# Decoder layer on 8 cores: queries, outputs and running sums of the dilated attention kept by residue of 16

## The diff under test

The queries of the second mixer are stored by residue of 16 within each 512 positions: column 32 r + m of a tile holds position 16 m + r. Output banks and running sums of these pairs have the same order; the tables of dilations 1 and 4 have their columns permuted to it. Reading order is restored where `oT` is written. Keys and values stay as they were, as does the first mixer. The copy of the queries reads its bank with a step of 16, the copy into `acc32` writes runs of 32, the multiplication into `oT` writes with a step of 16.

```diff
+def kept_queries(row, r, at, n):
+    if r == 1:
+        tile = row[:, at // TT * TT:at // TT * TT + TT].rearrange("p (r b m) -> p b r m", r=16, m=8)
+        first = at % TT // 128
+        return tile[:, first:first + n // 128]
+    if r == 4:
+        return row[:, at // TT * TT:at // TT * TT + TT].rearrange("p (s r m) -> p r s m", s=4, r=4)[:, at % TT]
+    return row[:, at // 2048 * 2048:at // 2048 * 2048 + 2048].rearrange("p (t r m) -> p r t m", r=16, m=32)[:, at % 2048]
...
-            part = acc32[:, h, 2048 * n:2048 * n + 2048].rearrange("p (i r) -> p r i", r=16)
-            return part[:, 4 * c:4 * c + 4, :]
+            part = acc32[:, h, 2048 * n:2048 * n + 2048].rearrange("p (t r m) -> p r t m", r=16, m=32)
+            return part[:, 4 * c:4 * c + 4]
+
+        def by_residue(v):
+
+            return v.rearrange("p (m r) -> p r m", r=16)
...
                                 kk = bqk[p % 2][rows, 1, ks:ks + r * 127 + 1:r]
-                                qq = bqk[p % 2][rows, 0, qs:qs + r * (nq - 1) + 1:r]
+                                qq = kept_queries(bqk[p % 2][rows, 0, :], r, qs, nq)
...
-                                mm = pe.matmul(pall[h * 64:h * 64 + 64, out_bank(g) + what, o0:o0 + ostep * (nq - 1) + 1:ostep],
-                                               lhsT=w, rhs=pt[i % NPT][:, h, col0:col0 + nq], start=i == first and n == 0,
+                                out = pall[h * 64:h * 64 + 64, out_bank(g) + what, :]
+                                prob = pt[i % NPT][:, h, col0:col0 + nq]
+                                if p < 4:
+                                    out = out[:, o0:o0 + nq]
+                                elif r == 16:
+                                    out = out[:, 128 * o0:128 * o0 + nq]
+                                else:
+                                    out = kept_queries(out, r, o0, nq)
+                                mm = pe.matmul(out, lhsT=w, rhs=prob, start=i == first and n == 0,
                                                stop=i == last and n == len(parts) - 1)
...
-                        dst = bqk[0][:, 0, t * TT:(t + 1) * TT]
+                        dst = bqk[0][:, 0, t * TT:(t + 1) * TT].rearrange("p (r m) -> p r m", r=16)
+                        src = by_residue(src)
...
-                    dve.tensor_copy(out=bqk[p % 2][:, i % 2, t * TT:(t + 1) * TT],
-                                    in_=pall[:, SLOT_BANK[("Q", i)], :]).then_inc(qk_done, 1)
+                    dst, src = bqk[p % 2][:, i % 2, t * TT:(t + 1) * TT], pall[:, SLOT_BANK[("Q", i)], :]
+                    if i % 2 == 0:
+                        dst, src = dst.rearrange("p (r m) -> p r m", r=16), by_residue(src)
+                    dve.tensor_copy(out=dst, in_=src).then_inc(qk_done, 1)
...
-                    dve.tensor_tensor(out=oT[n % 4][:], in0=src, in1=rec[n % 2][:], op=ALU.mult).then_inc(oT_done, 1)
+                    dst, by = oT[n % 4][:, :], rec[n % 2][:, :]
+                    if GROUPS[i][1] == "b":
+                        dst = by_residue(dst)
+                        src = src.rearrange("p (r m) -> p r m", r=16)
+                        by = by.rearrange("p (r m) -> p r m", r=16)
+                    dve.tensor_tensor(out=dst, in0=src, in1=by, op=ALU.mult).then_inc(oT_done, 1)
...
-                et[:, 4 + j * 3 + pi, h, 0:256] = tab(2.0 ** (-(head + 1)) * r, 128)
+                et[:, 4 + j * 3 + pi, h, 0:256] = tab(2.0 ** (-(head + 1)) * r, 128)[:, _order(r)]
```

More of the change, by code:

```diff
@@ L36, in score_parts @@
     if r == 1 and k == 0:
-        return [(b, b, 256, 0, 4 * t, 0, 1), (b + 256, b + 256, 256, 256, 4 * t + 2, 256, 1)]
+        return [(b, b, 256, 0, 4 * t, 0), (b + 256, b + 256, 256, 256, 4 * t + 2, 256)]
     if r == 1:
-        out = [(b + 128, b + 128, 256, 128, 4 * t + 1, 128, 1), (b + 384, b + 384, 128, 384, 4 * t + 3, 384, 1)]
-        return [(b - 128, b, 128, 0, 4 * t - 1, 0, 1)] * (t > 0) + out
+        out = [(b + 128, b + 128, 256, 128, 4 * t + 1, 128), (b + 384, b + 384, 128, 384, 4 * t + 3, 384)]
+        return [(b - 128, b, 128, 0, 4 * t - 1, 0)] * (t > 0) + out
     if r == 16:
@@ L45, in score_parts @@
         rhos = range(4 * c, 4 * c + 4)
-        return [(rho, rho, 128, 128 * i, rho, i if r == 4 else 128 * i, 4 if r == 4 else 1) for i, rho in enumerate(rhos)]
+        return [(rho, rho, 128, 128 * i, rho, i) for i, rho in enumerate(rhos)]
     out = []
@@ L49, in score_parts @@
         rho = 4 * c + 2 * k + i
-        o0, ostep = (rho, 4) if r == 4 else (128 * (2 * k + i), 1)
-        out += [(b - span + rho, b + rho, 128, 256 * i, per * (t - 1) + rho, o0, ostep),
-                (b + rho, b + rho, 128, 256 * i + 128, per * t + rho, o0, ostep)]
-    return out
+        out += [(b - span + rho, b + rho, 128, 256 * i, per * (t - 1) + rho, 2 * k + i),
+                (b + rho, b + rho, 128, 256 * i + 128, per * t + rho, 2 * k + i)]
+    return out
+def kept_queries(row, r, at, n):
[6 more added lines that the diff above has]
+    return row[:, at // 2048 * 2048:at // 2048 * 2048 + 2048].rearrange("p (t r m) -> p r t m", r=16, m=32)[:, at % 2048]
 def attention_units():
@@ L568, in _ @@
                     slot_free(("S", i))
-                    for ks, qs, nq, col0, _vb, _o0, _ostep in score_parts(r, t, c, k):
+                    for ks, qs, nq, col0, _vb, _o0 in score_parts(r, t, c, k):
                         for h in range(2):
@@ L575, in _ @@
                                 kk = bqk[p % 2][rows, 1, ks:ks + r * 127 + 1:r]
-                                qq = bqk[p % 2][rows, 0, qs:qs + r * (nq - 1) + 1:r]
-                            mm = pe.matmul(pall[:, SLOT_BANK[("S", i)] + h, col0:col0 + nq], lhsT=kk, rhs=qq, start=True, stop=True)
+                                qq = kept_queries(bqk[p % 2][rows, 0, :], r, qs, nq)
+                            out = pall[:, SLOT_BANK[("S", i)] + h, col0:col0 + nq]
+                            mm = pe.matmul(out, lhsT=kk, rhs=qq, start=True, stop=True)
                     mm.then_inc(score_mm, 1)
@@ L603, in _ @@
                     parts = score_parts(r, t, c, k)
-                    for n, (_ks, _qs, nq, col0, vb, o0, ostep) in enumerate(parts):
+                    for n, (_ks, _qs, nq, col0, vb, o0) in enumerate(parts):
                         for what in range(2):
@@ L732, in _ @@
                         act.wait_ge(sum_done, 8 * (GROUPS[i][0] - 4))
-                    act.activation(out=acc_of(i, 1), in_=pall[:, out_bank(i) + 1, :].rearrange("p (r i) -> p r i", r=4),
+                    act.activation(out=acc_of(i, 1), in_=pall[:, out_bank(i) + 1, :].rearrange("p (r t m) -> p r t m", r=4, m=32),
                                    func=AF.Copy).then_inc(r16_act, 1)
@@ L880, in _ @@
                             dve.wait_ge(sum_done, 8 * (p - 4))
-                        dve.tensor_copy(out=acc_of(i, 0), in_=pall[:, out_bank(i), :].rearrange("p (r i) -> p r i", r=4)
+                        dve.tensor_copy(out=acc_of(i, 0), in_=pall[:, out_bank(i), :].rearrange("p (r t m) -> p r t m", r=4, m=32)
                                         ).then_inc(r16_dve, 1)
@@ L1197, in _perm_a, with _order @@
     return np.array(idx)
+def _order(r):
+    n = np.arange(256)
+    if r == 1:
+        return n // 128 * 128 + 16 * (n % 8) + n % 128 // 8
+    if r == 4:
+        return n // 128 * 128 + 4 * (n % 32) + n % 128 // 32
+    return n
 def _etab():
```

## What the kernel has to compute

```python
B_PATTERNS = ((128, 1), (512, 4), (2048, 16))

def mixer_b(qb, kb, vb):
    ...
    for (w, r) in B_PATTERNS:
        Lr = S // r
        qr = q.reshape(Bn, B_HEADS, Lr, r, HEAD_DIM).swapaxes(2, 3)[:, :, :, None]
        kr = k.reshape(Bn, B_HEADS, Lr, r, HEAD_DIM).swapaxes(2, 3)
        vr = v.reshape(Bn, B_HEADS, Lr, r, HEAD_DIM).swapaxes(2, 3)
        o, lse = banded_attention(qr, kr, vr, slope, w // r, r)
        outs.append(o[:, :, :, 0].swapaxes(2, 3).reshape(Bn, B_HEADS, S, HEAD_DIM))
        lses.append(lse[:, :, :, 0].swapaxes(2, 3).reshape(Bn, B_HEADS, S))
    wts = jax.nn.softmax(jnp.stack(lses, 0), axis=0)
    o = jnp.sum(wts[..., None] * jnp.stack(outs, 0).astype(jnp.float32), axis=0)
    return o.astype(qb.dtype).transpose(0, 2, 1, 3).reshape(Bn, S, B_W)
```

## Where the time went without the edit

| | |
|---|---|
| time, median of 3 runs | 1720.64 us (1720.59 to 1725.7) |
| profiled execution: span of its slowest core | 1725.3 us |
| spans of the 8 cores | 1708.4 to 1725.3 us |
| TensorE busy | 1609.0 us (93%) |
| VectorE busy | 1096.8 us (64%) |
| ScalarE busy | 805.1 us (47%) |
| GpSimd busy | 664.3 us (39%) |

### One profiled run, no edit

How to read it: one execution, slowest core, us unless ns; L and a number is a source line. 1 busy time by engine, 2 the same in 40 slices (tenths; PEclk the granted TensorE clock), 3 DMA queues, 4 the chain that set the end, 5 groups by cost and what they waited for, 6 DMA issues and landing times.

```text
span 1725.3 us, 33555 instructions; the slowest of 8 cores (1708.4 to 1725.3 us)
## 1 busy us (share of the span) xinstructions
PE 1609.0 (93%) x10873; PEld 795.6 (46%) x11056; DVE 1096.8 (64%) x1665; ACT 805.1 (47%) x1063; POOL 664.3 (39%) x971
## 2 busy tenths in 40 slices
PE   3899998989999967999999999999999999999996
PEld 1445454555545534444444444444444444444443
DVE  0344445665666767794794794794794794794773
ACT  0355556665666845551541541542542542542450
POOL 1000000000000225375475575575565565565534
PEclk9899999999999788999999999999999999999999
DMA  9567867877685442971531531541541541531421
GB/s 143 104 139 130 165 136 174 185 153 176 161 190 126 157 147 57 261 212 46 208 125 59 197 133 50 199 144 50 196 147 50 196 135 62 195 100 64 155 74 49
DMA packets 100107, 235.08 MB, mean 136 GB/s; under 512 B 22368, under 2 KB 70624, under 8 KB 84448
## 3 DMA queue, kind: packets, MB, share of 16 engines
q1 hardware_dynamic: 72448, 199.37, 34.9%
q0 software_dynamic: 27488, 33.56, 14.5%
HBM read 228.70 MB, written 49.28 MB: 161 GB/s over the span
## 4 chain that ended last, share of the span: by engine, by line
PE 77%; DMA 8%; issue 6%; DVE 4%; POOL 3%; ACT 2%; SPq 1%; DVEq 0%; ACTq 0%; POOLq 0%
PE pall L641 29%; PE pall L662 16%; PE pall L510 6%; PE pall L608 6%; PE pall L542 5%; PE pall L557 5%; PE pall L577 4%; DMA sb_tabA<-etab 3%; PE pall L537 3%; DMA sb_wo<-w_o 2%; POOL sb_xr L967 1%; DMA sb_xb<-x_d 1%; DVE sb_pt L871 1%; DMA sb_wu<-wup_d 1%; PE pall L532 1%
## 5 line engine op out<-in xcount | busy, mean ns | idle before, releaser
L641 PE MATMUL pall<-sb_hT,sb_wu 128*128 128x512 bf16 x2746 | 618.3, 380 | 8.5 <-DMA sb_wu<-wup_d 3.1
L641 PEld LDWEIGHTS pall<-sb_hT,sb_wu 128*128 128x128 bf16 x2816 | 274.7, 98 | 333.0 <-issue 7.2
L778 ACT ACTIVATE sb_ys<-pall,sb_cst 128x512 f32<-128x512 f32 x352 | 254.2, 773 | 305.5 <-PE pall L641 283.9
L718 ACT ACTIVATE sb_pt<-pall 128x1024 bf16<-128x1024 f32 (+1 forms) x236 | 238.4, 1016 | 189.6 <-PE pall L577 187.6
L662 PE MATMUL pall<-sb_wd,sb_gT 128*128 128x512 bf16 x1383 | 303.9, 379 | 1.4
L1033 POOL TENSOR_TENSOR sb_gT<-sb_ys 128x512 bf16<-128x512 f32 x176 | 191.9, 1091 | 128.6 <-ACT sb_ys L758 128.6
L662 PEld LDWEIGHTS pall<-sb_wd,sb_gT 128*128 128x128 bf16 x1408 | 136.6, 98 | 163.9 <-issue 2.8
L916 DVE SCALAR_TENSOR_TENSOR sb_ys<-pall,sb_cst,sb_ys 128x512 f32<-128x512 f32 x176 | 131.3, 746 | 79.4 <-ACT sb_ys L778 78.5
L758 ACT ACTIVATE sb_ys<-sb_ys 128x512 f32<-128x512 f32 x176 | 110.6, 629 | 128.5 <-POOL sb_ys L1045 126.7
L967 POOL TENSOR_TENSOR sb_xr<-sb_xr,sb_gb 128x1024 f32<-128x1024 f32 x64 | 151.3, 2363 | 43.5 <-DVE sb_xr L818 43.0
L608 PE MATMUL pall<-sb_pt,sb_ones 128*64 128x128 bf16 (+1 forms) x1488 | 163.4, 277 | 0.0
(11 more groups left out here) (75 smaller groups left out, 1524.0 us busy)
## 6 DMA issues: line engine op xcount, KB each, us to landing
sb_wu<-wup_d SPq DMA_DIRECT2D x88, 1024.0 KB, 5.0
sb_xb<-x_d SPq DMA_DIRECT2D x24, 1024.0 KB, 7.8
sb_xr<-x SPq DMA_DIRECT2D x32, 512.0 KB, 6.0
y<-sb_xr SPq DMA_DIRECT2D x31, 512.0 KB, 2.7
wup_d<-w_up POOLq DMA_DIRECT2D x11, 1024.0 KB, 22.2
sb_xb<-xT POOLq DMA_DIRECT2D x8, 1024.0 KB, 16.1
x_d<-sb_xb SPq DMA_DIRECT2D x8, 1024.0 KB, 5.5
accT_d<-sb_oT SPq DMA_DIRECT2D x64, 128.0 KB, 5.8
```

The lines of the kernel that those rows point to most:

```text
L641: mm = pe.matmul(pall[:, pair_banks(u)[half], :], lhsT=wu[k % NWU][:, kc, off + half * 128:off + half * 128 + 128], rhs=hT[t % 2][:, kc, : ...
L718: act.activation(out=pt[i % NPT][:, :, lo:512], in_=pall[:, SLOT_BANK[("S", i)]:SLOT_BANK[("S", i)] + 2, lo:512], func=AF.Exp, scale=0.125 ...
L778: act.activation(out=ys[n % NY][:, half, 0:TT], in_=pall[:, pair_banks(PAIRS_T * t + i)[half], :], func=AF.Identity, scale=col(C_CW + cc * ...
```

## A guess before measuring

TensorE was taken to bound pairs 4 to 7, busy 93% of some 325 us. Of 40 + 36 = 76 us saved there about half was to arrive: 1720.6 - 40 = 1681 us, 8 times in 10 within 1655 to 1709.

## Measured

Change in run time: +0.2%.

The changed kernel takes 1726.78 us against 1722.71 us (medians of 20 runs each); the ratio is 1.002, 95% interval 1.001 to 1.0029, so it is 0.1 to 0.3% slower. TensorE's work fell by 59 us, and nothing of it arrived. These are the page's first lines of the changed kernel (busy us, share of the span, instructions).

The account below looks back on a forecast made before the run.

Parts of the forecast that it names:

- TensorE's saving: Score and value matmuls, pairs 4 to 7: runs of 32 cost what neighbours do, 76 us less TensorE work.
- The fear that the keys, which stay stepped, or the runs of 8 would eat this up: Matmuls, pairs 4 to 7: stepped keys may keep part of 36 us; runs of 8 might cost 43 us more.
- VectorE gets it back: 32 stepped stores of normalised output offset the cheaper running-sum stores (1038 to 691 ns); VectorE stays near 68%, 222 us.
- The step of half: Pairs 4 to 7: with three engines nearly equally loaded and two score slots, about half of 76 us arrives, 40 us.
- The way to the other side: Dilation 1's runs of 8 cost 43 us more, stepped keys hold scores, 25 us won: 1739 us; slower had chance 0.05.
- Other terms: Running-sum copies fall from 1038 ns to 691 on VectorE and ScalarE; stepped query and key copies perhaps cost some back.

## Looking back

### Why the prediction was wrong

It forecast 1681 us, 40 us less than before; measured were 1726.78 us against 1722.71, ratio 1.002 (1.001 to 1.0029).

**TensorE's saving: the mechanism was right, the size near.** The prediction took 76 us off TensorE's matmuls, for queries and outputs in runs of 32 instead of steps of 4 and 16. Its busy time fell from 1609.0 to 1549.8 us, 59 us, with part of it at a lower granted clock than before (below). Eight score matmuls fell from 1.08 us to 0.40 or 0.46 (step of sixteen) and from 0.58 to 0.35 (step of four), sixteen value matmuls from 0.99 to about 0.6. The fear that the keys, which stay stepped, or the runs of 8 would eat this up did not come true. The Trainium skill (Advanced Engine Details and Errata, Memory Cachelines) says of PSUM that every two consecutive elements should be contiguous for best throughput; the trace agrees: outputs four columns apart cost 0.99 us, runs of 8 no more than whole rows.

**The step that failed: "VectorE gets it back".** The prediction weighed the stepped store of the normalised output as equal to the stepped store of the running sums that went away, about 0.35 us each, and so kept VectorE's work at 222 us, 68% of the stretch. The one stored fp32 in 1038 ns, 64 bytes apart; the other stores bf16, 32 bytes apart, and takes 2340 ns against 692 before, 1.65 us more, 53 us over 32 of them. In pairs 4 to 6 VectorE was busy for 203.5 of 269.2 us, 76% (this and all figures of pairs 4 to 6 and of pair 7 below are means of the eight cores). The rows at hand had no stepped bf16 store, and the number was carried over from another element width. This store is the main cause of the outcome. With this multiplication writing neighbouring columns, so that the reading order is not restored, the changed kernel took 1707.16 us, ratio 0.9887 (0.9864 to 0.991), 23 us less than with the stepped store. Put alone into the kernel before, the stepped store cost 23.5 us (1.0136, 1.0109 to 1.0163). With the order restored by stepped fp32 reads instead, 1154 ns for one multiplication, the changed kernel took 1711.39 us, ratio 0.991 (0.9882 to 0.9938): so done, the change pays. The store costs less than its 53 us of VectorE's time; TensorE, busy for 220.3 us in these pairs, was still the fuller engine. The value matmuls' waits for the table product, the mask and ALiBi factor that VectorE multiplies in, were on the slowest core 5.7 us before, 33.4 in the changed kernel and 23.3 in it without the stepped store. The granted clock is part of the price: it was 0.975 in pairs 4 to 6 before, 0.940 in the changed kernel and 0.979 in it without the stepped store. Of the 17.7 us between the last two in these pairs 7 to 8 are TensorE's matmuls taking longer (busy 220.3 against 212.7 us) and 10 to 11 its idle time (48.9 against 38.8). The clock did not simply follow idle time: with the stepped store alone in the kernel before it was 0.946, with 23.4 us idle.

**The step of half: true of pairs 4 to 6, false of pair 7.** "About half of the 76 us" was to come through, 40 us. Without the dear store 19.5 us did. In pairs 4 to 6 TensorE's busy time fell by 48.9 us (261.6 to 212.7) and the stretch by 22.9 (274.4 to 251.5), about half. The prediction counted pair 7's 43 of 172 units with the others and named its idle time without pricing it; there busy time fell by 12.6 us (40.3 to 27.7) and the stretch not at all (50.2 and 50.6). In pair 7 a chain of eight loads and scalings of w_o through one tile, 41 us in the kernel before and 39 with shorter matmuls, ends in front of the first squares of the output projection. With the stepped store and also half of those loads left out (half of the projection weights are then wrong), pair 7 took 40.2 us, and the kernel 12 us less than without the store alone: 1698.92 us, ratio 0.9815 (0.9792 to 0.9838). With the stepped store left out and the value matmuls one unit later in the list, the waits for the table product fell to 0.8 us on the slowest core, yet the time was 1714.8 us, ratio 0.9919 (0.9892 to 0.9945), no less: TensorE waited more for x tiles (30.3 us there, 4.4 to 21.5 on the other cores) and, on these, for the exponentials. So what bounds pairs 4 to 6 once the multiplication is cheap is not settled.

**The way to the other side** that the prediction named, runs of 8 as dear as a step of four, did not happen: score matmuls of 256 columns, dilation 1's alone, took 281 ns on average against 284 before. The kernel ended on that side by another mechanism, which the prediction had counted as neutral.

**Other terms.** The copies into the running sums fell from a mean of 1038 ns to 710 on VectorE and from a median of 1057 ns to 593 on ScalarE, as forecast. The query copy's stepped read of its bank cost nothing: a median of 692 ns in both kernels.

### What to carry to other kernels

A layout that spares one engine its steps can hand them to another: price the one place where the order is restored by a row with the same element width, direction and step, and if there is none, call it the largest uncertainty. In this kernel order was better restored in the reads or at 4 bytes than in a 2-byte store: reading in order cost 1154 ns and an fp32 store plus a cast 1461 ns, where the bf16 store took 2340. And before a saving is spread over a stretch, look for a serial chain of transfers that runs beside it to the same end; it can take the saving of its whole section, as in pair 7 here.

### What the runs showed of the hardware

- VectorE, 512 columns by 128 partitions, product of two fp32 sources in SBUF: 692 ns with bf16 stored side by side, 2340 ns stored 32 bytes apart; 1034 ns with fp32 stored 64 bytes apart; 1154 ns with both sources read 128 bytes apart.
- Reads of a PSUM bank 64 bytes apart were free: medians of 692 ns in both kernels on VectorE, of 598 against 597 on ScalarE.
- At a granted clock of 0.50 sixteen value matmuls took 1.00 us, at the full clock 0.57.
- TensorE pays for steps of the streamed operand already at 8 bytes (0.58 us for eight score matmuls against 0.35), more at 32 bytes (1.08 against 0.40 to 0.46), while its weights, the keys, kept their steps of 8 and 32 bytes in all of these.
